# Expert gather of a hybrid decoder block: sixteen u rows in front, eleven slots, repeated v rows left out in thirty columns

## The chip, the cores and the metric

The kernel runs on all 8 cores of one Trainium2 chip. Each core computes 32 of the 256 output tokens with its own copy of the program; the cores exchange nothing. The metric is the time on the device in microseconds, that of the slowest core.

## The reference, cut to what matters

One decoder layer: RMSNorm, a combined projection, two parallel mixers (sparse attention and a state-space mixer), a gated merge, an output projection, and then a channel mixer that looks up experts. Only the last one is touched:

```python
def peer_ffn(h, w_q, sub_keys, u, v):
    q = (h @ w_q).reshape(B, S, PEER_HEADS, 2, PEER_D_KEY // 2)
    s = jnp.einsum('bshcd,hckd->bshck', q, sub_keys)
    s_top, i_top = lax.top_k(s, PEER_TOPK)                 # 16 of 128 keys, twice
    cand = s_top[..., 0, :, None] + s_top[..., 1, None, :]
    cand_idx = i_top[..., 0, :, None] * 128 + i_top[..., 1, None, :]
    best_s, best_pos = lax.top_k(cand.reshape(B, S, PEER_HEADS, -1), PEER_TOPK)
    experts = jnp.take_along_axis(cand_idx.reshape(...), best_pos, axis=-1)
    gate = jax.nn.softmax(best_s, axis=-1)
    act = gelu(jnp.einsum('btd,bthkd->bthk', h, u[experts]))
    return jnp.einsum('bthk,bthkd->btd', gate * act, v[experts])
```

For each token and each of 8 heads, 16 of 16,384 experts are chosen; an expert is a row of u and a row of v, 2,048 floats or 8 KB each. A core has 32 x 8 x 16 = 4,096 choices. The output is x + this sum, then a final RMSNorm.

## The kernel before

**Weights.** SyncE streams 1 MB pieces of the weights into `ring`, nine slots of 128 x 2048 floats (`SLOTS`), in the order `STREAM`; a slot is loaded again when the piece in it was used (`piece_used`). The last 16 pieces are `wqa` and `wqb`, the query weights of the expert lookup, for heads 0 to 3 and 4 to 7.

**Choosing.** The choices stand in 32 columns (`EXPERTS`): partition p is (head of four, token of 32), a column is one of 16 choices of the first or the second half of the heads (`PASSES` = 2). VectorE scores and chooses in `best_keys`, `best_pairs` and `experts_of` (`expert_ready`), once for each half; the second half comes between the first dot products. `diag_of_ids` puts the numbers on a diagonal, TensorE spreads them to all partitions (`spread_ids`, L745), and ScalarE keeps them in `ids_all` (`keep_ids`, L903 in the trace, `ids_kept`).

**Gathering.** GpSimd issues the gathers in the order of the list `gathers`: `LEAD` = 8 columns of u, then v0, u8, v1, u9 and so on. A gather is an indirect DMA of 128 rows (L892 for whole ones, L887 for those with rows left out, L881 for the quarters of the last). Gather number m goes into slot m of nine in turn, so it waits for the use of gather m - 9: `u_used` for a column of u, `v_used` for one of v.

**Using.** `u_dot` (VectorE, L1659) multiplies a column of u rows with the token's h and sums; ScalarE makes the gelu (`act_of`, L1111). The weight of a choice, gelu times gate, becomes a 128 x 32 matrix (`pick`) with which TensorE adds the v rows into banks 0 and 1 (`add_rows`, L799). For columns 0 to 4 that matrix is written straight away (`pick_own`, L1667).

**Repeated v rows.** In columns 5 to 29 (`PLAIN` = 5, `SHARED` = 30) a v row is fetched only where its expert stands for the last time. For column e: `compare` (VectorE, L1620, L1621) marks where the numbers of columns e to 29 equal that of the partition, into one of four buffers `equal`; `count_equal` (ScalarE, L1129) counts the marks; `row_or_none` (VectorE, L1627) makes a row number out of bounds where the count is over one, and the gather leaves that row out; `weight_parts` (ScalarE, L1119 to L1122) cuts the weight into three bf16 parts and `share_out` (VectorE, L1636) spreads them; `push` (TensorE, L787, one matmul for each column from e to 29) adds the weight to every later place of the same expert, in banks 2 to 7 with five columns each (`sum_ap`); `pick_sum` (VectorE, L1646, L1647) makes the matrix of column e from its sum. The gather of v rows of column e waits for `row_or_none`, and `add_rows` for `pick_sum`.

**Order.** Every engine's order is written out by hand. VectorE, for e from 5 to 29: `compare(e)`, `u_dot(e + 2)`, `share_out(e)`, `row_or_none(e)`, `pick_sum(e - 4)`. ScalarE: the count of e, then gelu and parts of e + 2. TensorE: `add_rows(0)`, the second spread, `add_rows(1)`, `add_rows(2)`, `push(5)` and on, from then on `push(e + 3)` ahead of `add_rows(e)`. `pick_sum(e)` waits for the pushes up to column e + 3. After the last v rows come the squares, the final norm and the store.

## Time and profile before

| | us |
|---|---|
| time, median of 3 runs (lowest, highest) | 783.32 (781.53, 784.10) |
| the profiled execution | 783.01 |
| its span, slowest core (core 2) | 781.3 |
| spans of the other cores | 777.8 to 780.9 |
| TensorE busy, share of the span | 583.3, 75% |
| VectorE busy | 363.3, 47% |
| ScalarE busy | 254.5, 33% |
| DMA, MB moved and mean GB/s | 258.32 MB, 331 GB/s |

The profile is of one execution. The weights are streamed until about 586 us; what follows is the expert lookup. Times in the rows are microseconds from the start of the core's span unless marked ns. A line number is that of the kernel before.

### The profile page before, as it was taken

How to read it: one execution, taken by the hardware profiler on the slowest of the kernel's cores; microseconds unless marked ns; L12 is line 12 of the kernel's file. 1: busy time of each engine (PE TensorE's matmuls, PEld its weight loads, DVE VectorE, ACT ScalarE, POOL GpSimd, SP SyncE). 2: the span in 40 equal slices, each digit the busy share in tenths (PEclk: the TensorE clock that was granted, in tenths of full speed). 3: DMA queues.
4: the chain of work that ended last, by engine and by line, in shares of the span. 5: the costliest groups of instructions: out<-in, count | busy, mean ns of one | idle time of the engine just before them, and what ended most of it. 6: DMA issues, size and time to landing. Idle time of an engine off the chain costs nothing.

```text
span 781.3 us, 11275 instructions; the slowest of 8 cores (777.8 to 781.3 us)
## 1 busy us (share of the span) xinstructions
PE 583.3 (75%) x4732; PEld 374.6 (48%) x4732; DVE 363.3 (47%) x645; ACT 254.5 (33%) x444; POOL 99.6 (13%) x84
## 2 busy tenths in 40 slices
PE   4799999999899999999996656665661454554355
PEld 3587878766568887887772200101220133221112
DVE  4834581535536564744541100001068689656641
ACT  3523231341425634322331100000212399744320
POOL 1200000000000000000000000000044268533230
PEclk9899999999999999999997755555676668555555
DMA  8999999999999999999999999999989999999995
GB/s 267 338 337 338 336 341 341 331 344 335 340 344 336 331 342 343 338 335 337 340 345 337 336 338 341 341 334 335 344 296 316 344 307 338 340 343 328 329 346 197
DMA packets 36689, 258.32 MB, mean 331 GB/s; under 512 B 4563, under 2 KB 4567, under 8 KB 5763
## 3 DMA queue, kind: packets, MB, share of 16 engines
q1 hardware_dynamic: 26784, 191.77, 72.4%
q0 software_dynamic: 9664, 65.30, 24.9%
q8 instruction: 37, 0.61, 0.3%
q10 hardware_dynamic: 192, 0.55, 0.3%
q14 instruction: 12, 0.10, 0.0%
HBM read 260.25 MB, written 0.26 MB: 333 GB/s over the span
## 4 chain that ended last, share of the span: by engine, by line
DMA 46%; PE 39%; issue 4%; DVE 4%; POOL 3%; ACT 3%; SPq 0%; POOLq 0%; DVEq 0%
PE bank L376 21%; DMA ring_sb<-peer_v,v_rows_sb 8%; PE bank L417 8%; DMA ring_sb<-w_bs 6%; DMA ring_sb<-peer_v,expert_sb 5%; DMA ring_sb<-w_bn 4%; DMA ring_sb<-w_wo 4%; DMA ring_sb<-w_wqa 3%; DMA ring_sb<-w_wqb 3%; DMA ring_sb<-w_b 3%; DMA ring_sb<-w_wink 3%; DMA ring_sb<-w_v 3%; POOL ring_sb L892 2%; DMA ring_sb<-w_x 2%; PE bank L393 1%
## 5 line engine op out<-in xcount | busy, mean ns | idle before, releaser
L1208 DVE TENSOR_TENSOR ring_lo_sb<-ring_sb,w_hi_sb 128x2048 fp32r<-128x2048 f32 x44 | 100.8, 2292 | 166.1 <-ACT w_hi_sb L903 165.8
L903 ACT ACTIVATE w_hi_sb<-ring_sb 128x2048 fp32r<-128x2048 f32 x44 | 84.1, 1911 | 187.6 <-DMA ring_sb<-w_x 80.6
L799 PE MATMUL bank<-ring_sb,g_row_sb 128*32 128x256 f32 x496 | 54.3, 581 | 94.2 <-DMA ring_sb<-peer_v,v_rows_sb 58.3
L417 PE MATMUL bank<-ring_sb,late_sb 128*32 128x512 f32 (+1 forms) x512 | 82.0, 766 | 47.4 <-DMA ring_sb<-w_wo 17.1
L376 PEld LDWEIGHTS bank<-h_hi_sb,w_hi_sb 128*128 128x128 f32 x576 | 71.5, 192 | 35.8 <-issue 29.7
L376 PE MATMUL bank<-h_hi_sb,w_hi_sb 128*128 128x256 f32 x576 | 78.8, 290 | 7.7 <-ACT w_hi_sb L903 6.2
L1659 DVE CUSTOM_DVE_ANT_0 ring_sb<-ring_sb,kT_sb 128x2048 f32<-128x2048 f32 x32 | 73.2, 2286 | 8.2 <-DMA ring_sb<-peer_u,expert_sb 8.0
L376 PE MATMUL bank<-h_lo_sb,w_hi_sb 128*128 128x256 f32 x576 | 75.8, 285 | 0.0
L892 POOL DMA_INDIRECT ring_sb<-peer_u,expert_sb x32 | 51.1, 1596 | 188.2 <-DVE expert_sb L1586 161.2
L376 PE MATMUL bank<-h_hi_sb,ring_lo_sb 128*128 128x256 f32 x576 | 74.9, 283 | 0.0
L799 PEld LDWEIGHTS bank<-ring_sb,g_row_sb 128*32 128x32 f32 x496 | 17.5, 147 | 116.1 <-DMA ring_sb<-peer_v,v_rows_sb 67.9
L376 PEld LDWEIGHTS bank<-h_lo_sb,w_hi_sb 128*128 128x128 f32 x576 | 72.6, 194 | 0.0
L376 PEld LDWEIGHTS bank<-h_hi_sb,ring_lo_sb 128*128 128x128 f32 x576 | 71.7, 192 | 0.0
L417 PEld LDWEIGHTS bank<-ring_sb,late_sb 128*32 128x32 f32 x512 | 16.0, 142 | 110.3 <-DMA ring_sb<-w_wo 41.1
L417 PE MATMUL bank<-ring_sb,h_end_sb 128*32 128x512 f32 x512 | 63.0, 599 | 0.0
L863 POOL DMA_DIRECT2D late_sb<-row_par x1 | 0.5, 521 | 380.8 <-PE bank L376 380.8
L1129 ACT ACTIVATE kT_sb<-equal_sb 128x3200 bf16<-128x3200 bf16 (+24 forms) x25 | 39.6, 1585 | 27.8 <-DVE equal_sb L1621 24.6
L887 POOL DMA_INDIRECT ring_sb<-peer_v,v_rows_sb x25 | 27.7, 1110 | 60.1 <-DVE dot_sb L1659 35.2
L787 PEld LDWEIGHTS bank<-shares_sb,equal_sb 128*128 128x128 bf16 x325 | 22.0, 126 | 23.2 <-issue 22.4
L787 PE MATMUL bank<-shares_sb,equal_sb 128*128 128x96 bf16 x325 | 26.8, 257 | 5.5 <-DVE shares_sb L1636 5.4
L1393 DVE SCALAR_TENSOR_TENSOR conv_buf_sb<-bank,given_sb,conv_buf_sb 128x255 f32<-128x255 f32 (+2 forms) x60 | 28.9, 482 | 2.1
L1646 DVE TENSOR_REDUCE g_row_sb<-bank 128x32 f32<-128x96 f32 x25 | 6.4, 257 | 39.9 <-PE bank L787 39.6
(285 smaller groups left out, 622.8 us busy)
## 6 DMA issues: line engine op xcount, KB each, us to landing
ring_sb<-w_mg SPq DMA_DIRECT2D x32, 1024.0 KB, 16.7
ring_sb<-w_q SPq DMA_DIRECT2D x16, 1024.0 KB, 12.9
ring_sb<-w_z SPq DMA_DIRECT2D x16, 1024.0 KB, 19.3
ring_sb<-w_x SPq DMA_DIRECT2D x16, 1024.0 KB, 16.3
ring_sb<-w_bn SPq DMA_DIRECT2D x16, 1024.0 KB, 22.6
ring_sb<-w_bs SPq DMA_DIRECT2D x16, 1024.0 KB, 26.4
ring_sb<-w_wo SPq DMA_DIRECT2D x16, 1024.0 KB, 26.0
ring_sb<-w_v SPq DMA_DIRECT2D x8, 1024.0 KB, 23.3
```

What stands on the lines that cost most here:

```text
L376: mm = pe.matmul(bank[o % 2][:, 0:S], w[:, k * P:(k + 1) * P], x[:, k * S:(k + 1) * S], start=(part == 0 and k == 0), stop=(part == 2 and ...
L393: mm = pe.matmul(bank[st][:, :], x[:, kt * S + st * P:kt * S + (st + 1) * P], w[:, k * 512:(k + 1) * 512], start=(quarter == 0 and part == ...
L417: mm = pe.matmul(b[j * OWN:(j + 1) * OWN, 0:cols], lhs(kt), w[:, at:at + cols], start=(kt == 0), stop=(kt == KT - 1 and kind not in bias_r ...
L787: mm = pe.matmul(sum_ap(later), equal[e % EQUALS][:, (later - e) * P:(later - e + 1) * P], share_ap(e), start=(e == PLAIN and later % 5 == ...
L799: mm = pe.matmul(bank[h][j * OWN:(j + 1) * OWN, 0:S].rearrange("p (q c) -> p q c", q=2), pick_ap(e), by_block[:, h, j], start=False, stop= ...
L887: pool.indirect_dma_start(slot_ap(n), None, a["peer_v"], bass.IndirectOffsetOnAxis(ap=v_rows[:, e:e + 1], axis=0), bounds_check=NKEY * NKE ...
L892: pool.indirect_dma_start(slot_ap(n), None, a["peer_" + kind], bass.IndirectOffsetOnAxis(ap=expert[:, e:e + 1], axis=0))\
L903: return act.activation(out, x, ACT.Copy)
L1129: act.activation(unread[:, 0:n], equal[e % EQUALS][:, 0:n], ACT.Copy, accum_out=count[:, e:e + 1])\
L1208: v.tensor_tensor(lo_ap(n), slot_ap(n), hi_of(m).bitcast(F32), ALU.subtract).then_inc(lo_ready, 1)
L1393: ins = v.scalar_tensor_tensor(out[:, back:S], u[:, 0:S - back], w(CONV - 1 - back), out[:, back:S], ALU.mult, ALU.add)
L1659: v.tensor_tensor_reduce(out=slot_ap(n), in0=slot_ap(n), in1=h_rep, scale=1.0, scalar=0.0, op0=ALU.mult, op1=ALU.add, accum_out=dot[:, e:e ...
```

## The change

The front of the gather list grows from 8 to 16 columns of u (`LEAD`). There are eleven places for gathers instead of nine (`ROUND`, `home`): the ring's nine, and the first half of `tok`, which holds the first diagonal of numbers until it is spread, and `vtok`, which holds the sub keys until the key scores are made. Repeated v rows are left out in columns 0 to 29 instead of 5 to 29, so compare, count, parts, shares, push and sum are done for five more columns, and `pick_own` only for the last two. VectorE's dot product in the loop is that of column e + 7 instead of e + 2 (`AHEAD`), and the sum made at the end of a turn is that of e - 5 instead of e - 4; it waits until the pushes have reached the end of its bank of five columns (`bank_end`). TensorE spreads the second half of the numbers before any v rows, pushes five columns first, and then stays five to nine columns ahead of the v rows; a push waits no longer for a pick. ScalarE weighs columns 4 and 5 before it keeps the second half of the numbers.

```diff
--- before.py
+++ after.py
@@ -65,8 +65,10 @@
 SMALL = SH + 3 * HEADS
 QUARTERS, QUARTER = 4, 512
 SHARED = EXPERTS - 2
-PLAIN = 5
-LEAD = 8
+ROUND = 11
+LEAD = 16
+AHEAD = 7
+BLOCKS = 5
...
@@ -271,7 +273,7 @@
         unread = top.bitcast(BF16)
 
         landed = [sem(f"landed{k}") for k in range(SLOTS)]
-        gathered = [sem(f"gathered{k}") for k in range(SLOTS)]
+        gathered = [sem(f"gathered{k}") for k in range(ROUND)]
...
@@ -322,15 +324,24 @@
 
         def sum_ap(e):
 
-            return bank[2 + e // 5][:, (e % 5) * PARTS * OWN:(e % 5 + 1) * PARTS * OWN]
+            return bank[2 + e // BLOCKS][:, (e % BLOCKS) * PARTS * OWN:(e % BLOCKS + 1) * PARTS * OWN]
 
         def gather_no(kind, e):
 
-            return N_STREAM + gathers.index((kind, e))
-
-        def gather_round(n):
-
-            return (n - N_STREAM) // SLOTS + 1
+            return gathers.index((kind, e))
+
+        def home(m):
+
+            k = m % ROUND
+            return slot_ap(N_STREAM + k) if k < SLOTS else (tok[:, 0:PIECE], vtok[:, :])[k - SLOTS]
+
+        def wait_gathered(eng, m):
+
+            eng.wait_ge(gathered[m % ROUND], 16 * (m // ROUND + 1))
+
+        def bank_end(e):
+
+            return (e // BLOCKS + 1) * BLOCKS
 
 
         @block.sync
@@ -779,51 +790,43 @@
                               x2_row[:, h * S:(h + 1) * S], start=True, stop=False)
             def push(e):
 
-                pe.wait_ge(ev("equal_made"), e - PLAIN + 1)
-                pe.wait_ge(ev("shares_made"), e - PLAIN + 1)
-                if e >= PLAIN + 4:
-                    pe.wait_ge(ev("picked"), e - 3)
+                pe.wait_ge(ev("equal_made"), e + 1)
+                pe.wait_ge(ev("shares_made"), e + 1)
                 for later in range(e, SHARED):
                     mm = pe.matmul(sum_ap(later), equal[e % EQUALS][:, (later - e) * P:(later - e + 1) * P], share_ap(e),
-                                   start=(e == PLAIN and later % 5 == 0), stop=True, skip_group_check=True)
+                                   start=(e == 0 and later % BLOCKS == 0), stop=True, skip_group_check=True)
                 mm.then_inc(ev("pushed"), 1)
 
             def add_rows(e):
 
-                n = gather_no("v", e)
-                pe.wait_ge(gathered[n % SLOTS], 16 * gather_round(n))
+                m = gather_no("v", e)
+                wait_gathered(pe, m)
                 pe.wait_ge(ev("picked"), e + 1)
-                by_block = slot_ap(n).rearrange("p (h q j c) -> p h j q c", h=2, q=2, j=J)
+                by_block = home(m).rearrange("p (h q j c) -> p h j q c", h=2, q=2, j=J)
                 for h in range(2):
                     for j in range(J):
                         mm = pe.matmul(bank[h][j * OWN:(j + 1) * OWN, 0:S].rearrange("p (q c) -> p q c", q=2),
                                        pick_ap(e), by_block[:, h, j], start=False, stop=False)
                 mm.then_inc(ev("v_used"), 1)
 
-            add_rows(0)
             spread_ids(1)
-            add_rows(1)
-            add_rows(2)
-            push(PLAIN)
-            add_rows(3)
-            push(PLAIN + 1)
-            add_rows(4)
-            push(PLAIN + 2)
-            for e in range(PLAIN, EXPERTS - 1):
-                if e + 3 < SHARED:
-                    push(e + 3)
+            pushes = 0
+            for e in range(EXPERTS - 1):
+                while pushes < min(e + BLOCKS + min(e // 4, 4), SHARED):
+                    push(pushes)
+                    pushes += 1
                 add_rows(e)
 
 
             def last_quarter(q):
 
                 e = EXPERTS - 1
-                n = gather_no("v", e) + q
-                pe.wait_ge(gathered[n % SLOTS], 16 * gather_round(n))
+                m = gather_no("v", e)
+                wait_gathered(pe, m + q)
                 for j in range(J):
                     at = q * QUARTER + j * P
                     mm = pe.matmul(bank[q // 2][j * OWN:(j + 1) * OWN, (q % 2) * P:(q % 2 + 1) * P],
-                                   pick_ap(e), slot_ap(gather_no("v", e))[:, at:at + P],
+                                   pick_ap(e), home(m)[:, at:at + P],
                                    start=False, stop=(q % 2 == 1))
                 mm.then_inc(ev("quarter_done"), 1)
 
@@ -863,35 +866,40 @@
             pool.dma_start(norm_rows, a["row_par"][:, 2 * COLS:]).then_inc(ev("norms_in"), 16)
             pool.wait_ge(ev("m_ready"), ST)
             pool.dma_start(sub_keys[:, :], a["sub_keys"]).then_inc(ev("sub_keys_in"), 16)
+            def wait_home_free(m):
+                if m < SLOTS:
+                    pool.wait_ge(piece_used, N_STREAM + m - SLOTS + 1)
+                elif m == SLOTS:
+                    pool.wait_ge(ev("ids_spread"), 4)
+                elif m == SLOTS + 1:
+                    pool.wait_ge(ev("key_scores"), PASSES)
+                else:
+                    last_kind, last = gathers[m - ROUND]
+                    pool.wait_ge(ev("u_used" if last_kind == "u" else "v_used"), last + 1)
+
             for m, (kind, e) in enumerate(gathers):
-                n = N_STREAM + m
                 if kind == "u" and e % TOPK == 0:
                     pool.wait_ge(ev("expert_ready"), e // TOPK + 1)
-                if m < SLOTS:
-                    pool.wait_ge(piece_used, n - SLOTS + 1)
-                else:
-                    last_kind, last = gathers[m - SLOTS]
-                    pool.wait_ge(ev("u_used" if last_kind == "u" else "v_used"), last + 1)
+                wait_home_free(m)
                 if (kind, e) == ("v", EXPERTS - 1):
                     pool.wait_ge(ev("last_rows_ready"), 1)
                     for q in range(QUARTERS):
                         if q > 0:
-                            last_kind, last = gathers[m + q - SLOTS]
-                            pool.wait_ge(ev("u_used" if last_kind == "u" else "v_used"), last + 1)
...
+                elif kind == "v" and e < SHARED:
+                    pool.wait_ge(ev("v_rows_ready"), e + 1)
+                    pool.indirect_dma_start(home(m), None, a["peer_v"],
                                             bass.IndirectOffsetOnAxis(ap=v_rows[:, e:e + 1], axis=0),
                                             bounds_check=NKEY * NKEY - 1, oob_is_err=False)\
-                        .then_inc(gathered[n % SLOTS], 16)
+                        .then_inc(gathered[m % ROUND], 16)
                 else:
-                    pool.indirect_dma_start(slot_ap(n), None, a["peer_" + kind],
+                    pool.indirect_dma_start(home(m), None, a["peer_" + kind],
...
 
 
         @block.scalar
@@ -1124,14 +1132,14 @@
 
             def count_equal(e):
 
-                act.wait_ge(ev("equal_made"), e - PLAIN + 1)
+                act.wait_ge(ev("equal_made"), e + 1)
                 n = (SHARED - e) * P
                 act.activation(unread[:, 0:n], equal[e % EQUALS][:, 0:n], ACT.Copy, accum_out=count[:, e:e + 1])\
                    .then_inc(ev("counted"), 1)
 
             def weigh(e):
                 act_of(e)
-                if PLAIN <= e < SHARED:
+                if e < SHARED:
                     weight_parts(e)
 
             for e in range(4):
@@ -1139,12 +1147,14 @@
             act.wait_ge(ev("choice_in"), 2)
             act.activation(choice_gate[:, TOPK:2 * TOPK], choice_gate[:, TOPK:2 * TOPK], ACT.Exp)\
                .then_inc(ev("choice_exp"), 1)
+            weigh(4)
+            weigh(5)
             keep_ids(1)
-            for e in range(4, PLAIN + 2):
-                weigh(e)
-            for e in range(PLAIN, SHARED):
+            weigh(6)
+            for e in range(SHARED):
                 count_equal(e)
-                weigh(e + 2)
+                if e + AHEAD < EXPERTS:
+                    weigh(e + AHEAD)
 
...@@ -1611,11 +1621,11 @@
 
             def compare(e):
 
-                if e == PLAIN:
+                if e == 0:
                     v.wait_ge(ev("ids_kept"), 4 * PASSES)
-                if e >= PLAIN + EQUALS:
-                    v.wait_ge(ev("pushed"), e - PLAIN - EQUALS + 1)
-                    v.wait_ge(ev("counted"), e - PLAIN - EQUALS + 1)
+                if e >= EQUALS:
+                    v.wait_ge(ev("pushed"), e - EQUALS + 1)
+                    v.wait_ge(ev("counted"), e - EQUALS + 1)
                 n = (SHARED - e) * P
                 st(v.tensor_scalar(equal[e % EQUALS][:, 0:n], ids_all[:, e * P:e * P + n], id_f[:, e:e + 1], None, ALU.is_equal))
                 v.tensor_tensor(equal[e % EQUALS][:, 0:P], equal[e % EQUALS][:, 0:P], tri_short[:, :], ALU.mult)\
@@ -1623,15 +1633,15 @@
 
             def row_or_none(e):
 
-                v.wait_ge(ev("counted"), e - PLAIN + 1)
+                v.wait_ge(ev("counted"), e + 1)
                 v.scalar_tensor_tensor(v_rows[:, e:e + 1], count[:, e:e + 1], float(NKEY * NKEY), id_low[:, e:e + 1],
                                        ALU.mult, ALU.add).then_inc(ev("v_rows_ready"), 1)
 
             def share_out(e):
 
-                v.wait_ge(ev("parts_ready"), e - PLAIN + 1)
-                if e >= PLAIN + 4:
-                    v.wait_ge(ev("pushed"), e - PLAIN - 3)
+                v.wait_ge(ev("parts_ready"), e + 1)
+                if e >= 4:
+                    v.wait_ge(ev("pushed"), e - 3)
                 part = parts[:, e * PARTS:(e + 1) * PARTS]
                 v.tensor_tensor(share_ap(e).rearrange("p (n t) -> p n t", n=PARTS),
                                 same[:, 0:OWN].unsqueeze(1).broadcast_to([P, PARTS, OWN]),
@@ -1639,8 +1649,8 @@
 
             def pick_sum(e):
 
-                v.wait_ge(ev("pushed"), min(e + 4, SHARED) - PLAIN)
-                v.wait_ge(ev("counted"), e - PLAIN + 1)
+                v.wait_ge(ev("pushed"), bank_end(e))
+                v.wait_ge(ev("counted"), e + 1)
                 if e >= PICKS:
                     v.wait_ge(ev("v_used"), e - PICKS + 1)
                 st(v.tensor_reduce(pick_ap(e), sum_ap(e).rearrange("p (n t) -> p t n", n=PARTS), AX.X, ALU.add))
@@ -1654,9 +1664,9 @@
 
             def u_dot(e):
 
-                n = gather_no("u", e)
-                v.wait_ge(gathered[n % SLOTS], 16 * gather_round(n))
-                v.tensor_tensor_reduce(out=slot_ap(n), in0=slot_ap(n), in1=h_rep, scale=1.0, scalar=0.0,
+                m = gather_no("u", e)
+                wait_gathered(v, m)
+                v.tensor_tensor_reduce(out=home(m), in0=home(m), in1=h_rep, scale=1.0, scalar=0.0,
                                        op0=ALU.mult, op1=ALU.add, accum_out=dot[:, e:e + 1]).then_inc(ev("u_used"), 1)
 
             def pick_own(e):
@@ -1673,28 +1683,24 @@
             v.wait_ge(ev("h_rep_kept"), J)
             u_dot(0)
             u_dot(1)
-            pick_own(0)
             best_keys(1)
             u_dot(2)
-            pick_own(1)
             best_pairs()
             u_dot(3)
-            pick_own(2)
             experts_of(1)
             diag_of_ids(1)
             u_dot(4)
-            pick_own(3)
             u_dot(5)
-            pick_own(4)
             u_dot(6)
-            for e in range(PLAIN, SHARED):
+            for e in range(SHARED):
                 compare(e)
-                u_dot(e + 2)
+                if e + AHEAD < EXPERTS:
+                    u_dot(e + AHEAD)
                 share_out(e)
                 row_or_none(e)
-                if e >= PLAIN + 4:
-                    pick_sum(e - 4)
-            for e in range(SHARED - 4, SHARED):
+                if e >= BLOCKS:
+                    pick_sum(e - BLOCKS)
+            for e in range(SHARED - BLOCKS, SHARED):
                 pick_sum(e)
             for e in range(SHARED, EXPERTS):
                 pick_own(e)
```

## Rows read from the trace of the kernel before

**Rows 1.** The page: GB/s of 40 slices, a DMA queue, pushes of TensorE.

```profile
GB/s 267 338 337 338 336 341 341 331 344 335 340 344 336 331 342 343 338 335 337 340 345 337 336 338 341 341 334 335 344 296 316 344 307 338 340 343 328 329 346 197
...
q0 software_dynamic: 9664, 65.30, 24.9%
...
L787 PE MATMUL bank<-shares_sb,equal_sb 128*128 128x96 bf16 x325 | 26.8, 257 | 5.5 <-DVE shares_sb L1636 5.4
```

**Rows 2.** Stretches of core 2: us, length, busy (x instructions) by engine, PEclk, DMA share, GB/s.

```profile
575.00:580.00 5.00, 4.34 (x34) 1.50 (x31) 2.97 (x5) 0.18 (x1) 4.39 (x3) 0.62 0.72 262
625.00:630.00 5.00, 3.23 (x41) 2.31 (x37) 3.76 (x7) 4.80 (x11) 2.11 (x3) 0.50 0.98 297
630.00:635.00 5.00, 3.19 (x40) 1.96 (x32) 4.21 (x7) 4.81 (x10) 2.20 (x2) 0.66 0.95 285
635.00:640.00 5.00, 2.21 (x39) 1.44 (x39) 4.24 (x7) 4.81 (x10) 4.39 (x3) 1.00 0.96 303
630.70:663.80 33.10, 16.30 (x235) 11.12 (x227) 29.36 (x59) 31.16 (x72) 27.04 (x15) 0.80 1.00 328
663.80:774.00 110.20, 54.66 (x505) 24.45 (x509) 57.77 (x136) 44.99 (x135) 37.27 (x35) 0.53 0.97 332
```

**Rows 3.** Chain that ended last, core 2: start us, us, what.

```profile
778.26 0.55 DVE late_sb L1715
```

**Rows 4.** Timeline of GpSimd, core 2: start us, us, line, what, idle before and releaser.

```profile
593.29 0.94 POOL L892 DMA_INDIRECT ring_sb<-peer_v,expert_sb  x1 [0.30 <-issue]
...
612.55 2.96 POOL L892 DMA_INDIRECT ring_sb<-peer_u,expert_sb  x1 [7.90 <-DVE dot_sb L1659]
...
623.55 1.51 POOL L892 DMA_INDIRECT ring_sb<-peer_u,expert_sb  x1 [6.79 <-DVE dot_sb L1659]
```

**Rows 5.** Core 7: two stretches of one microsecond, and a gather in GpSimd's timeline.

```profile
621.00:622.00 1.00, 0.00 (x0) 0.00 (x0) 1.00 (x2) 0.90 (x5) 0.65 (x1) 0.50 0.22 90
622.00:623.00 1.00, 0.00 (x0) 0.00 (x0) 1.00 (x1) 1.00 (x1) 0.00 (x0) 0.50 0.81 147
...
620.14 1.51 POOL L892 DMA_INDIRECT ring_sb<-peer_u,expert_sb  x1 [6.47 <-DVE dot_sb L1659]
```

**Rows 6.** Timeline of ScalarE, core 2.

```profile
618.63 0.60 ACT L903 ACTIVATE mT_sb<-bank 128x512 int16<-128x512 f32 x1 [0.36 <-PE bank L745]
...
625.11 2.85 ACT L1129 ACTIVATE kT_sb<-equal_sb 128x3200 bf16<-128x3200 bf16 x1
...
627.97 0.19 ACT L1111 ACTIVATE act_row_sb<-dot_sb 128x1 f32<-128x1 f32 x1
...
629.75 2.75 ACT L1129 ACTIVATE kT_sb<-equal_sb 128x3072 bf16<-128x3072 bf16 x1
```

**Rows 7.** Timeline of VectorE, core 2.

```profile
609.99 2.28 DVE L1659 CUSTOM_DVE_ANT_0 ring_sb<-ring_sb,kT_sb 128x2048 f32<-128x2048 f32 x1
...
620.78 0.30 DVE L1667 TENSOR_SCALAR g_row_sb<-const_sb,act_row_sb,choice_gate_sb 128x32 f32<-128x32 f32 x1 [6.07 <-ACT act_row_sb L1111]
...
623.20 1.05 DVE L1620 TENSOR_SCALAR equal_sb<-mT_sb,id_f_sb 128x3200 bf16<-128x3200 int16 x1
624.28 0.23 DVE L1621 TENSOR_TENSOR equal_sb<-equal_sb,tri_short_sb 128x128 bf16<-128x128 bf16 x1
624.42 2.28 DVE L1659 CUSTOM_DVE_ANT_0 ring_sb<-ring_sb,kT_sb 128x2048 f32<-128x2048 f32 x1
...
628.09 0.16 DVE L1627 SCALAR_TENSOR_TENSOR v_rows_sb<-count_sb,id_low_sb 128x1 int32<-128x1 f32 x1 [1.21 <-ACT kT_sb L1129]
...
645.64 0.26 DVE L1646 TENSOR_REDUCE g_row_sb<-bank 128x32 f32<-128x96 f32 x1
```

**Rows 8.** Timeline of TensorE, core 2: the second spread.

```profile
613.32 5.27 PE L745 MATMUL bank<-tok_sb,const_sb 128*128 128x512 f32 x8
```

**Rows 9.** Second choice of experts, VectorE, cores 0 and 2.

```profile
606.73 0.17 DVE L1586 SCALAR_TENSOR_TENSOR expert_sb<-kT_sb 128x16 int32<-128x16 f32 x1
...
605.78 0.18 DVE L1586 SCALAR_TENSOR_TENSOR expert_sb<-kT_sb 128x16 int32<-128x16 f32 x1
```

10 lines of the change are left out of this document (4 added, 6 removed).

## The prediction

> **What bounds the kernel now.** I read the page's slices first: from the second slice to the last but one the core's DMA engines move 329 to 346 GB/s, with dips to 296, 316 and 307 in the part that gathers experts [rows 1]. The kernel is a stream of 258 MB through a pipe of about 340 GB/s, so a time is won by moving fewer bytes or by never letting the pipe run dry, and lost by letting it run dry. Then the stretches of the last 200 us: 262 GB/s in 575 to 580 (nothing asked for yet), 297, 285 and 303 GB/s in 625 to 640, and 332 GB/s on average from 663.8 us to the last byte at 774 [rows 2]. The chain that ended last goes through the last gathers and 7 us of final work, its last vector instruction at 778.3 [rows 3]. That ending is not changed.
>
> How deep is the pipe's queue? GpSimd issues a gather as soon as the slot's last reader is done, so its waits name that reader. On core 2 the gather of u11 was issued at 623.55, after 6.8 us of waiting for a dot product, and data then came at 285 to 303 GB/s for 15 us [rows 2, 4]: against 340 that is (43 + 55 + 37) x 5 / 340 = 2.0 us lost. On core 7 the same wait let the pipe run empty: share 0.22 in 621 to 622, back at 0.81 in the microsecond after, where the gather was issued at 620.14 [rows 5]. That gives me a price that I need below: from the issue of a gather to its data, 2.1 us. The bound is thus the bytes, and where it is not, the consumers' order of work (VectorE and ScalarE) that frees slots.
>
> **Part 1, bytes.** The software queue carried 65.30 MB [rows 1]; 64 gathers of 1.0486 MB, 1.05 MB of sub keys and 0.04 MB of small rows are 68.20 MB, so 2.90 MB or 354 rows of 8 KB are left out now, in columns 5 to 29. A row of column e is left out if the same expert stands again in a later shared column, so its chance goes with the (29 - e) columns behind it and half its own: the sum of 29.5 - e is 312.5 over columns 5 to 29 and 137.5 over 0 to 4. So the change leaves out 354 x 0.44 = 156 rows more, 1.28 MB, at 340 GB/s **3.8 us less**. Below nothing it can't be.
>
> **Part 2, the added work.** Five more columns go through compare (VectorE), count (ScalarE), parts (ScalarE), shares, row number and sum (VectorE) and push (TensorE). A column costs ScalarE the count, 2.85 us at 25 blocks of 128 and 2.75 at 24, so 0.107 a block and 3.4 at 30, and 1.8 us for gelu and parts (from 627.97 to the next count at 629.75) [rows 6]. Together 5.2 us for column 0, and 0.11 less for each column after. VectorE has compare 1.2 + 0.2, dot product 2.3, and 0.2 to 0.7 for shares, row number and, from the sixth column on, the sum [rows 7]: it can't begin the next compare before this column's count has ended, which makes 4.9 us. **ScalarE sets the pace.** TensorE gets 140 matmuls more, 0.08 us of busy time and 0.26 of duration each, so 12 to 36 us, while it is idle for 1.8 to 2.8 us of every 5 in this stretch; they cost nothing by themselves [rows 1, 2]. Its rows in PSUM are unchanged in size (six banks hold 30 blocks), and the five pick_own steps that VectorE loses, 0.2 us each, are all it gets back.
>
> **Part 3, what is moved.** Sixteen u rows are in front, so the first v gather is number 16 instead of 8, and it now needs a count, which needs all experts' numbers on all partitions. Eleven slots instead of nine let the u gathers up to number 15 go out early: number 11 needs dot product 0, number 15 dot product 4. Both extra slots are free well before the second choice at 605.8, which stands behind the key scores and the first spread [rows 9]. So the starved place of now, 623.55, goes: number 15 can be issued at 611.5, when dot product 4 has ended (it now starts at 609.99 and loses three picks of 0.2) [rows 7]. The cost comes later. A dot product now runs only once per column, seven ahead of it, so u7 + e is used in column e, at ScalarE's pace, while the ring wants them freed at the pipe's pace.
>
> I walk it through for core 2.
> - Dot products 4, 5, 6 end at 611.7, 613.9 and 616.1.
> - ScalarE does gelu and parts for 4 and 5 before it keeps the second half of the numbers: until 615.7. TensorE has had the spread's first two products ready (it needs no v row first any more; the spread of eight took 5.3 us) [rows 8]. The four copies, 0.6 us each, of which the last two wait for their products for some 0.4 us as the last now does, take 3.2 us: 618.9, where the last now ends at 619.2 [rows 6].
> - Compare 0 ends at 620.4, where compare 5 now ends at 624.5 [rows 7]. Gelu and parts of 6 are done by 620.7.
> - Eight columns take 8 x 5.2 - 0.107 x 28 = 38.6 us, so column 8 starts its count at 659.3. Dot product 15, in column 8, ends at 661.4; number 14, one column before, at 656.9; 13 at 652.3.
> - With eleven slots gather 24 (v4) needs dot product 13, gather 25 (u20) number 14, and gather 26 (v5) number 15. So v5 is issued at 661.4 and its data starts at 663.5.
>
> What does the pipe have until then? In the kernel of now the gathers from number 16 on are 48 x 128 - 354 = 5,790 rows, 47.4 MB. 36.6 of them move from 663.8 on and 10.8 before, at 328 GB/s [rows 2], so number 16 begins at 630.8; with the change the first sixteen are as many bytes, and end at the same time or a little before. Numbers 16 to 25 are five u rows of 3.1 us and five v gathers with 484 rows of 640, 11.7 us: 27 us of data, until 657.5. **So the pipe stands idle for about 6 us between 645 and 663.5.** From v5 on it goes again: columns are down to 4.2 us, with a pair of gathers in each that is worth 5.5 us, so the backlog grows and no later wait reaches the path. The sums that wait for whole banks hold v0 until the sum of column 5, at 649 (count 5 begins at 645.6 and takes 2.9), so it is used by 651; u21, which needs its slot, isn't due before 662.
>
> **The sum, core 2.** From v5 on there are 4,509 rows, 36.94 MB (108 of v5, 11 u gathers, 24 v gathers less 335 rows, two whole ones; the shares by column as in part 1). At the 332 GB/s of now over the same stretch [rows 2] that is 111.3 us: last byte at 774.8, against 774.0. In other words 3.8 us of bytes and some 1.4 us of the thin queue are won, 6 are lost. All 156 rows lie in v0 to v4, ahead of the gather that waits: they only lengthen the idle time.
>
> **The slowest core.** The end is now set by the chain of dot products, so by who chooses last: core 0 has its second choice at 606.73, core 2 0.95 us earlier at 605.78 (its compare of column 5 waited for other things) [rows 9]. Core 0 also leaves out some 18 rows less, 0.4 us. So core 0 ends at 774.8 + 1.35 = 776.2, 2.2 us behind core 2 of now. For the thin queue behind 663.5 I add 0.8 (between nothing and the 2.0 us lost in 625 to 640, below the middle, as the backlog grows at once). Span 781.3 + 3.0 = 784.3; the profiled execution took 783.01 with a span of 781.3, 1.7 outside: **786.0 us**. That execution lies 0.3 below the median of 783.32, about what can be measured of this kernel, 0.3% or 2.3 us.
>
> **The Trainium skill against the rows.** GpSimd takes 0.94 us for a gather where VectorE is idle, and 2.96 at 612.55 beside VectorE's work [rows 4]. "SBUF — State Buffer", section "SBUF: two separate sides", says that GpSimd can't write its descriptors while VectorE holds the port that both share in a fast mode, and blocks for that whole instruction. The compares are the fast ones, 3,840 elements instead of 3,200; by this rule the gather of v5 could be 2 us later, and the sum 788. I keep it inside the range. "DMA: Bandwidth & Descriptors", section "Anatomy of one DMA — SWDGE (gpsimd) path", gives a fixed 2.0 us for such a DMA, mostly completion; core 7's row has 2.1 before the data flows, so by the page the restart would be cheaper, and the sum 784.5.
>
> **Rivals.**
> - *The pipe never runs dry* (faster). For it: eleven slots, and compares that start 4 us earlier than now. Against it: the walk above. It decides if dot product 15 ends by 655.4, for which a column has to cost 4.1 us on average instead of 4.8. Then 783.0 - 3.8 - 1.0 (half of the thin queue's loss) = 778.2.
> - *Gains and idle time cancel* (same). Restart in 1 us, copies and first columns 1 us quicker, full rate behind it: 786.0 - 1.1 - 1.0 - 0.8 = 783.1.
> - *Bank by bank* (slower). v0 is held until the sum of column 5; if the pushes 0 to 4, 30 matmuls or 2.5 us each at first, and what stands behind them in TensorE's order bring that behind 662, then u21 and all behind it wait for a column: 4 to 5 us, 790.5. It decides if v0 is used over 11 us later than I have it; that TensorE has nothing else to do then speaks against it.
> - *The five columns leave out little* (not what it says). The best choices may repeat more rarely than the later ones. In the forecast that changes nothing, for the reason just given; with a pipe that never runs dry it gives 778.2 + 3.8 = 782.0.
>
> **Chances.** Forecast 786.0, its own range 783.5 to 788.5: 0.52. Never dry 0.20, cancel 0.15, bank by bank 0.08, little left out beside a full pipe 0.05. The forecast's own range lies across the bound at 785.7, with 0.18 of its 0.52 below. Faster by over 0.3% (below 781.0): 0.20. Within: 0.15 + 0.05 + 0.18 = 0.38. Slower: 0.34 + 0.08 = 0.42. The range goes from the first rival, 778, to the third, 790.5.
>
> **What would show it.** The stretch 645 to 665 with a DMA share clearly under 0.95 and some 6 us missing, GpSimd waiting there for dot products; counts on ScalarE back to back from 620 to 660 with compare 8 near 659; last gather issued at 745 instead of 761; software queue near 64.0 MB; cores 0 and 2 the slowest. It is wrong if the pipe is full throughout (first rival), if the first v row is used much later than 650 (third), or if the rate behind 665 is above 340.

## The result and the profile after

| | before | after |
|---|---|---|
| device time, median | 781.8 us (781.23 to 784.1, run beside it) | 790.36 us (789.28 to 790.83) |
| ratio to before | | 1.0100, 95% interval 1.0084 to 1.0116 |
| span of the profiled execution | 781.3 us (core 2) | 789.1 us (core 6) |
| spans of the eight cores | 777.8 to 781.3 us | 784.8 to 789.1 us |

The change makes the kernel 1.0% slower, 8 us where 3 were forecast. The page of the slowest core of after, core 6: span, slices (19.7 us each), software queue, counts and pushes.

```profile
span 789.1 us, 11655 instructions; the slowest of 8 cores (784.8 to 789.1 us)
...
GB/s 275 337 343 345 331 336 344 339 335 338 341 347 344 328 339 342 343 341 331 340 341 340 337 335 348 343 337 340 333 286 341 296 284 211 302 346 340 341 317 212
...
q0 software_dynamic: 9664, 64.39, 24.5%
...
L1137 ACT ACTIVATE kT_sb<-equal_sb 128x3840 bf16<-128x3840 bf16 (+29 forms) x30 | 55.4, 1846 | 6.6 <-DVE equal_sb L1631 6.5
L796 PE MATMUL bank<-shares_sb,equal_sb 128*128 128x96 bf16 x465 | 35.9, 254 | 23.0 <-DVE shares_sb L1646 23.0
```

Up to 610 us the slices are much like those of [rows 1], but for one (341 where before has 316); behind that, where before has one dip (307 GB/s), after has 296, 284, 211 and 302, four slices in a row. The windows of core 6 show where in them the pipe is thin (columns: busy time and count of each engine, granted clock, share of the DMA engines, GB/s).

```profile
620.00:645.00 25.00, 10.60 (x116) 9.02 (x114) 18.73 (x27) 23.20 (x46) 8.38 (x6) 0.57 0.86 279
645.00:685.00 40.00, 22.06 (x310) 15.15 (x310) 35.91 (x75) 38.21 (x85) 21.98 (x14) 0.76 0.79 248
...
625.00:630.00 5.00, 2.56 (x30) 2.37 (x30) 3.66 (x7) 4.81 (x10) 2.00 (x2) 0.50 0.48 162
...
655.00:660.00 5.00, 2.42 (x46) 1.62 (x42) 4.08 (x9) 4.81 (x11) 1.70 (x2) 1.00 0.52 182
660.00:665.00 5.00, 3.40 (x39) 2.31 (x39) 4.44 (x11) 4.74 (x14) 0.73 (x1) 0.66 0.67 246
665.00:670.00 5.00, 3.40 (x67) 2.62 (x71) 4.71 (x10) 4.72 (x12) 4.18 (x3) 1.00 0.52 159
...
667.30:685.00 17.70, 8.58 (x128) 5.52 (x126) 17.02 (x37) 16.90 (x40) 15.26 (x9) 0.82 0.94 281
...
685.00:778.00 93.00, 52.12 (x509) 23.30 (x513) 48.04 (x131) 36.65 (x105) 37.13 (x32) 0.61 0.99 338
...
626.00:627.00 1.00, 1.00 (x16) 1.00 (x15) 0.32 (x2) 0.97 (x4) 0.00 (x0) 0.50 0.52 205
627.00:628.00 1.00, 1.00 (x14) 0.86 (x11) 0.96 (x2) 0.87 (x5) 0.30 (x1) 0.50 0.10 41
628.00:629.00 1.00, 0.07 (x1) 0.00 (x0) 1.00 (x2) 0.97 (x3) 0.81 (x1) 0.50 0.06 25
629.00:630.00 1.00, 0.00 (x0) 0.00 (x0) 1.00 (x1) 1.00 (x1) 0.88 (x1) 0.50 0.73 147
610.50:614.00 3.50, 3.50 (x4) 1.16 (x4) 3.50 (x3) 1.20 (x5) 1.09 (x1) 0.56 1.01 349
617.30:620.80 3.50, 3.48 (x4) 1.18 (x4) 0.00 (x0) 1.06 (x2) 0.00 (x0) 0.55 0.97 363
```

The pipe is all but empty from 627 to 629, runs at 0.6 of its rate between 655 and 670 (196 GB/s on average), and is full only behind 685. (The last two lines are read further down.) The same core in the kernel before, over the same two stretches:

```profile
620.00:645.00 25.00, 13.36 (x158) 8.57 (x158) 20.85 (x37) 23.42 (x53) 16.82 (x11) 0.64 0.95 315
645.00:685.00 40.00, 21.09 (x256) 12.99 (x252) 30.41 (x65) 29.47 (x73) 24.17 (x17) 0.67 1.00 340
```

This closes the account of core 6. Up to 685 us before has moved 315 x 25 + 340 x 40 = 21.5 MB there and after 16.9 MB. The saved rows are 65.50 - 64.39 = 1.1 MB of the difference of 4.6; the other 3.5 MB are time that the pipe stood thin or idle, 10.3 us at 340 GB/s. Core 6's span went from 779.1 to 789.1 us, so the thin and idle time accounts for it. The other cores of after show the same: 247 to 260 GB/s between 645 and 685 where all of before had 339 to 342.

Who keeps the pipe waiting is seen on GpSimd's timeline of core 6 (start, duration, and in brackets the idle time before it and what ended it; L900 gathers u rows, L895 v rows).

```profile
612.91 2.75 POOL L900 DMA_INDIRECT ring_sb<-peer_u,expert_sb  x1 [7.89 <-DVE dot_sb L1669]
627.70 1.11 POOL L895 DMA_INDIRECT ring_sb<-peer_v,v_rows_sb  x1 [12.04 <-DVE v_rows_sb L1637]
...
650.16 0.94 POOL L900 DMA_INDIRECT ring_sb<-peer_u,expert_sb  x1 [2.62 <-DVE dot_sb L1669]
655.68 1.49 POOL L895 DMA_INDIRECT ring_sb<-peer_v,v_rows_sb  x1 [4.58 <-DVE dot_sb L1669]
659.79 0.94 POOL L900 DMA_INDIRECT ring_sb<-peer_u,expert_sb  x1 [2.62 <-DVE dot_sb L1669]
665.21 1.59 POOL L895 DMA_INDIRECT ring_sb<-peer_v,v_rows_sb  x1 [4.47 <-issue]
```

From u15 at 612.91 nothing is issued for 12 us, until the first column's row number is there. From v3 at 645.98 on each gather (v3, u19, v4, u20, v5) waits for the dot product of one column, so that the queue behind the pipe stays close to empty. VectorE's rows of core 6 give the moments:

```profile
659.44 0.08 DVE L1669 DVE_READ_ACCUMULATOR2_ANT dot_sb<- 128x1 f32 x1
...
661.74 2.28 DVE L1669 CUSTOM_DVE_ANT_0 ring_sb<-ring_sb,kT_sb 128x2048 f32<-128x2048 f32 x1
663.95 0.08 DVE L1669 DVE_READ_ACCUMULATOR2_ANT dot_sb<- 128x1 f32 x1
```

Dot product 14 ends at 659.52 and u20 goes out at 659.79; number 15 ends at 664.03 (663.95 + 0.08) and v5 goes out at 665.21. The kernel before has such waits too (6.79 us at 623.55 [rows 4], and 4.13 at 673.27 on core 2), but with enough issued ahead of them: in every stretch of 10 us from 640 to 700 that core moves 336 GB/s or more.

What precedes the 12 us is on ScalarE of core 6: gelu and parts for columns 4 and 5, then the copies of the experts' numbers (mT_sb, from TensorE's product), then the first counts.

```profile
616.69 1.07 ACT L911 ACTIVATE mT_sb<-bank 128x512 int16<-128x512 f32 x2
619.44 0.60 ACT L911 ACTIVATE mT_sb<-bank 128x512 int16<-128x512 f32 x1 [1.68 <-PE bank L756]
620.88 0.60 ACT L911 ACTIVATE mT_sb<-bank 128x512 int16<-128x512 f32 x1 [0.84 <-PE bank L756]
...
623.16 3.39 ACT L1137 ACTIVATE kT_sb<-equal_sb 128x3840 bf16<-128x3840 bf16 x1
...
628.33 3.28 ACT L1137 ACTIVATE kT_sb<-equal_sb 128x3712 bf16<-128x3712 bf16 x1
...
661.85 2.55 ACT L1137 ACTIVATE kT_sb<-equal_sb 128x2816 bf16<-128x2816 bf16 x1
```

One column costs 628.33 - 623.16 = 5.17 us, as forecast (5.2); but the copies take from 616.69 to 621.48, 4.8 us, where I had 3.2. They wait for TensorE, whose products of the spread are these.

```profile
610.49 3.52 PE L756 MATMUL bank<-tok_sb,const_sb 128*128 128x512 f32 x4 [17.14 <-DVE tok_sb L1618]
617.32 3.52 PE L756 MATMUL bank<-tok_sb,const_sb 128*128 128x512 f32 x4 [3.32 <-ACT mT_sb L911]
```

Four products in 3.52 us, at a granted clock of 0.56 and 0.55 (the windows 610.5 to 614 and 617.3 to 620.8 above); the kernel before did eight in 5.27 us [rows 8].

The end of the kernel is as before: the data of v30, the last whole gather, is used at 780.09 (before, on core 2, 772.46), and the last vector instruction begins 5.8 us behind that in both, at 785.89 (before 778.26).

### The profile page after: what moved, and what is told of

The parts are those of the page before. It is cut to its first block, busy times and chain, and to the rows that moved or that the text cites. A ratio compares the mean times of both kernels' runs of the same rounds, so it can differ in the third digit from the quotient of the medians.

```text
span 789.1 us, 11655 instructions; the slowest of 8 cores (784.8 to 789.1 us)
## 1 busy us (share of the span) xinstructions
PE 594.2 (75%) x4872; PEld 383.0 (49%) x4872; DVE 371.5 (47%) x670; ACT 276.0 (35%) x484; POOL 99.7 (13%) x84
## 2 busy tenths in 40 slices
DMA packets 36691, 257.44 MB, mean 326 GB/s; under 512 B 4674, under 2 KB 4678, under 8 KB 5874
## 3 DMA queue, kind: packets, MB, share of 16 engines
q0 software_dynamic: 9664, 64.39, 24.5%
## 4 chain that ended last, share of the span: by engine, by line
DMA 43%; PE 39%; ACT 6%; DVE 6%; issue 3%; POOL 1%; DVEq 0%; POOLq 0%
PE bank L387 21%; PE bank L428 8%; DMA ring_sb<-w_wo 7%; DMA ring_sb<-peer_v,v_rows_sb 6%; DMA ring_sb<-w_wqb 4%; DMA ring_sb<-peer_v,expert_sb 4%; DMA ring_sb<-w_wqa 3%; DMA ring_sb<-w_bn 3%; DMA ring_sb<-w_bs 3%; DMA ring_sb<-w_b 3%; DMA ring_sb<-w_wink 3%; DMA ring_sb<-w_v 3%; ACT kT_sb L1137 3%; DMA ring_sb<-w_x 3%; PE bank L404 1%
## 5 line engine op out<-in xcount | busy, mean ns | idle before, releaser
L808 PE MATMUL bank<-ring_sb,g_row_sb 128*32 128x256 f32 x416 | 43.8, 562 | 40.5 <-DMA ring_sb<-peer_v,v_rows_sb 33.5
L1669 DVE CUSTOM_DVE_ANT_0 ring_sb<-ring_sb,kT_sb 128x2048 f32<-128x2048 f32 x27 | 61.6, 2287 | 21.3 <-DMA ring_sb<-peer_u,expert_sb 21.1
L900 POOL DMA_INDIRECT ring_sb<-peer_u,expert_sb x27 | 44.6, 1653 | 189.1 <-PE bank L428 165.0
L1137 ACT ACTIVATE kT_sb<-equal_sb 128x3840 bf16<-128x3840 bf16 (+29 forms) x30 | 55.4, 1846 | 6.6 <-DVE equal_sb L1631 6.5
L796 PE MATMUL bank<-shares_sb,equal_sb 128*128 128x96 bf16 x465 | 35.9, 254 | 23.0 <-DVE shares_sb L1646 23.0
L796 PEld LDWEIGHTS bank<-shares_sb,equal_sb 128*128 128x128 bf16 x465 | 31.1, 125 | 39.4 <-issue 33.1
L808 PEld LDWEIGHTS bank<-ring_sb,g_row_sb 128*32 128x32 f32 x416 | 14.5, 144 | 60.0 <-DMA ring_sb<-peer_v,v_rows_sb 41.5
L895 POOL DMA_INDIRECT ring_sb<-peer_v,v_rows_sb x25 | 28.5, 1141 | 52.2 <-DVE v_rows_sb L1637 31.4
L756 PE MATMUL bank<-tok_sb,const_sb 128*128 128x512 f32 x16 | 11.5, 869 | 20.5 <-DVE tok_sb L1618 17.1
## 6 DMA issues: line engine op xcount, KB each, us to landing
ring_sb<-w_mg SPq DMA_DIRECT2D x32, 1024.0 KB, 17.2
```

The source lines that it names most:

```text
L756: pe.matmul(bank[6 + n % 2][:, :], ones, ids_diag[p][:, c * 512:(c + 1) * 512], start=True, stop=True)\
L796: mm = pe.matmul(sum_ap(later), equal[e % EQUALS][:, (later - e) * P:(later - e + 1) * P], share_ap(e), start=(e == 0 and later % BLOCKS = ...
L808: mm = pe.matmul(bank[h][j * OWN:(j + 1) * OWN, 0:S].rearrange("p (q c) -> p q c", q=2), pick_ap(e), by_block[:, h, j], start=False, stop= ...
L895: pool.indirect_dma_start(home(m), None, a["peer_v"], bass.IndirectOffsetOnAxis(ap=v_rows[:, e:e + 1], axis=0), bounds_check=NKEY * NKEY - ...
L900: pool.indirect_dma_start(home(m), None, a["peer_" + kind], bass.IndirectOffsetOnAxis(ap=expert[:, e:e + 1], axis=0))\
L1137: act.activation(unread[:, 0:n], equal[e % EQUALS][:, 0:n], ACT.Copy, accum_out=count[:, e:e + 1])\
```

## The experiments

All of them compute the reference's output in full. They were run in four groups (1 to 4, 5 to 8, 9 to 11, and 12), in which the kernel before took 782.7, 780.5, 795.5 and 793.9 us, so only ratios to the before of the same group are compared. A ratio of 1.0100 is about +7.8 us. A window in the text is that of the run's slowest core; where it is held against after, the same core of after is named.

**1. Dot products nine ahead of their column instead of seven.** If u rows used at ScalarE's pace are the cause, this alone should undo the loss.

```diff
             u_dot(6)
+            u_dot(7)
+            u_dot(8)
             for e in range(SHARED):
                 compare(e)
-                if e + AHEAD < EXPERTS:
-                    u_dot(e + AHEAD)
+                if e + AHEAD + 2 < EXPERTS:
+                    u_dot(e + AHEAD + 2)
```

> VectorE makes two dot products more (7 and 8) before its first compare, where it now idles for about 4.5 us, and that of column e + 9 in the loop instead of e + 7; ScalarE's order is unchanged. Theory (dot products at ScalarE's column pace hold the slots, so the pipe runs dry until v5 goes out): dot product 15 comes two columns, 9 us, earlier; of the 11 us that the slowest core's pipe lacks in 645 to 685 us some 6 to 8 return: 782 to 785 us. Rival (the sums that wait bank by bank hold the slots): v0 is used as late as before, 789 to 791. Rival (the added gathers are limited by the counts alone, which give the v rows' numbers): 788 to 790.

Measured: 781.29 us, ratio 0.9970 (0.9949 to 0.9991), 10 us less than after and a little more than the 6 to 8 us expected. Its windows (core 2, the slowest), and behind them the second window of core 2 in after:

```profile
620.00:645.00 25.00, 11.35 (x135) 10.65 (x136) 19.32 (x31) 24.00 (x47) 12.66 (x8) 0.50 0.86 278
645.00:685.00 40.00, 22.57 (x326) 14.55 (x323) 36.82 (x75) 38.14 (x86) 28.40 (x18) 0.79 0.99 325
...
645.00:685.00 40.00, 24.81 (x328) 16.47 (x329) 36.81 (x79) 38.12 (x87) 23.95 (x15) 0.72 0.86 258
```

The second stretch is nearly full again, 325 GB/s against 258, with no column made cheaper and no byte less. (325 - 258) x 40 / 340 = 7.9 us, most of the gain. The first stretch is as poor as on core 2 of after (283 GB/s): another cause, which lies ahead of the first count.

**2. The 156 rows fetched again.** The index list of columns 0 to 4 is the full one, all else as in after.

```diff
                     pool.wait_ge(ev("v_rows_ready"), e + 1)
+                    rows = expert if e < 5 else v_rows
...
-                                            bass.IndirectOffsetOnAxis(ap=v_rows[:, e:e + 1], axis=0),
+                                            bass.IndirectOffsetOnAxis(ap=rows[:, e:e + 1], axis=0),
```

> The v rows of columns 0 to 4 are all fetched, though still after their counts; the sums give the repeated ones a weight of zero, so the output is the same. 1.0 to 1.3 MB more per core. Theory (all of these rows lie ahead of the gather that waits, so they only fill idle time): same as the changed kernel, 789.8 to 791.2. Rival (the bytes left out are worth their transfer time wherever they lie): 3.0 to 3.8 us more, 793.5 to 794.

Measured: 790.38 us, ratio 1.0095 (1.0067 to 1.0123): the time of after. The window on core 5, the slowest here:

```profile
645.00:685.00 40.00, 22.10 (x301) 14.40 (x302) 36.81 (x75) 38.14 (x86) 22.73 (x16) 0.71 0.87 274
```

Its queue carried 65.50 MB, 1.06 more than core 5 in after (64.44), and the rate of 645 to 685 is 274 GB/s instead of the 247 of that core, which is 1.08 MB more in the same 40 us. The rows fit into the time in which the pipe waited. The saving of this change is worth nothing as it stands.

**3. Sums one by one.** The sum of column e waits for the pushes up to column e + 3, not for a whole bank of columns, and v rows are used earlier.

```diff
                 pe.wait_ge(ev("shares_made"), e + 1)
+                if e >= 4:
+                    pe.wait_ge(ev("picked"), e - 3)
...
-                v.wait_ge(ev("pushed"), bank_end(e))
+                v.wait_ge(ev("pushed"), min(e + 4, SHARED))
...
-                if e >= BLOCKS:
-                    pick_sum(e - BLOCKS)
-            for e in range(SHARED - BLOCKS, SHARED):
+                if e >= 4:
+                    pick_sum(e - 4)
+            for e in range(SHARED - 4, SHARED):
```

> The waiting for a whole bank is undone: the sum of column e is made in column e + 4 once the pushes up to e + 3 are done, and a push waits for the pick four columns back, as in the kernel before. Theory (ScalarE's pace and the dot products decide): v0 is used one column earlier and nothing waits for it, so 789.5 to 791.5. Rival (bank by bank holds the v slots and so the u gathers behind): 3 to 5 us faster, 785 to 787.

Measured: 790.61 us, ratio 1.0099 (1.0077 to 1.0121). The edit did what it should: on core 3, v0 is used 26.0 us after the first count and not 28.5. The time doesn't change, so the rival "bank by bank" falls. In after itself TensorE used v0 at 651.63 on core 6, where I had 651.

**4. ScalarE slower by 0.9 us in each of the first eight columns.** Two copies of 256 elements that nobody needs, ahead of the count.

```diff
                 n = (SHARED - e) * P
+                if e < 8:
+                    for n in range(2):
+                        st(copy(unread[:, 3840:4096], equal[e % EQUALS][:, 0:256]))
+                n = (SHARED - e) * P
                 act.activation(unread[:, 0:n], equal[e % EQUALS][:, 0:n], ACT.Copy, accum_out=count[:, e:e + 1])\
```

> ScalarE makes two more small copies, 0.3 to 0.45 us each, ahead of each of the first eight counts: 5 to 7 us more on ScalarE until dot product 15, nothing else changed. Theory (ScalarE's column pace sets when v5 goes out, and everything behind v5 is bytes): the whole of it reaches the end, 795 to 798. Rival (VectorE's own order or the pipe decides, ScalarE has slack): under 2 us, 790 to 792.5.

Measured: 798.24 us, ratio 1.0202 (1.0173 to 1.0231), 0.0102 or 8.0 us above after. The cost of the pair and of a column, on ScalarE of core 3:

```profile
623.42 0.85 ACT L911 ACTIVATE kT_sb<-equal_sb 128x256 bf16<-128x256 bf16 x2
624.30 3.40 ACT L1141 ACTIVATE kT_sb<-equal_sb 128x3840 bf16<-128x3840 bf16 x1
...
629.48 0.85 ACT L911 ACTIVATE kT_sb<-equal_sb 128x256 bf16<-128x256 bf16 x2
630.36 3.30 ACT L1141 ACTIVATE kT_sb<-equal_sb 128x3712 bf16<-128x3712 bf16 x1
```

A column is now 6.06 us against 5.17, 0.89 more, and 8 x 0.89 = 7.1 us. What is added to ScalarE's eight columns comes out at the end one for one, as far as the intervals let one tell. Together with the first experiment this shows the chain that sets the time: ScalarE's column, the dot product behind it, the slot, the gather.

**5. After with nine slots.**

```diff
-ROUND = 11
+ROUND = 9
```

(The two extra places are then not used, and their two waits are left out with them.)

> The changed kernel with nine places for gathers instead of eleven; everything else as changed. Theory (dot product 15 frees the place that the pipe waits for): with nine places that dot product frees the place of gather 24 (v4) instead of 26 (v5), so one v gather of 100 rows and one of u, 5.5 us, come on top behind it: 795 to 797.5 us. Rival (the places were never short, the counts alone delay the v gathers): 789.5 to 791.5.

Measured: 795.34 us, ratio 1.0211 (1.0183 to 1.0240), 0.0111 or 8.7 us above after by the ratios, where 4.6 to 7.1 were expected above it. GpSimd's row of core 0, the slowest, shows the mechanism:

```profile
662.34 1.22 POOL L895 DMA_INDIRECT ring_sb<-peer_v,v_rows_sb  x1 [4.09 <-DVE dot_sb L1669]
```

This is v4, 0.8 us after dot product 15. On core 0 of after the gather that waits for dot product 15 is v5, at 663.56, and v4 was out at 654.04. So with nine slots one gather of v and one of u come on top behind the same wait. The sign is right; the size is 1.6 us above the upper bound, and no run explains that part.

**6. Before with eleven slots.** The two regions alone, with eight u rows in front, as before.

```diff
+ROUND = 11
...
-            return N_STREAM + gathers.index((kind, e))
+            return gathers.index((kind, e))
+        def home(m):
+            k = m % ROUND
+            return slot_ap(N_STREAM + k) if k < SLOTS else (tok[:, 0:PIECE], vtok[:, :])[k - SLOTS]
```

> The kernel before with eleven places for gathers instead of nine, nothing else changed. Theory (its GpSimd waits of 6 to 8 us for dot products at 612 to 624 us let the pipe run thin or empty, 2.0 to 3.5 us by core): with two more places those gathers go out 9 us earlier, 1 to 2.5 us faster than before, 780.3 to 781.7 us where before is 782.7. Rival (the pipe's queue was deep enough, the low rates there have another cause): no change, 782.3 to 783.1.

Measured: 780.64 us beside 780.53, ratio 0.9999 (0.9989 to 1.0009). A miss. The thin stretch is filled (core 2, the slowest):

```profile
625.00:630.00 5.00, 3.67 (x54) 2.46 (x51) 4.16 (x8) 4.74 (x12) 3.04 (x2) 0.74 0.99 333
630.00:635.00 5.00, 2.21 (x41) 1.42 (x39) 4.21 (x7) 4.74 (x12) 3.03 (x3) 1.00 0.99 308
635.00:640.00 5.00, 1.89 (x22) 1.70 (x22) 4.29 (x8) 4.74 (x13) 3.65 (x3) 0.78 0.98 324
```

333, 308 and 324 GB/s stand where 297, 285 and 303 stood [rows 2], 1.2 us by their sum, and nothing of it arrives in the time. The 1.4 us that my forecast booked as won from the thin queue are not there; 1.2 us are 0.15% of the time, outside the interval. The trace shows where they go. On core 2 most bytes are through by 766: the four stretches of 2 us from 764 to 772 have 250, 98, 33 and 27 GB/s, where the kernel before still moves 342, 332, 283 and 295. Yet the data of v30 is used only at 770.24, 2.2 us before the 772.46 of the kernel before, and 1.3 of these lie between the groups of runs (781.8 and 780.5 us for the same kernel). What the fuller queue wins is waited for again at the end, at a DMA share of 0.24 to 0.07. Why some of the data comes so late isn't shown.

**7. The second half of the numbers kept first.** ScalarE copies them before gelu and parts of columns 4 to 6, and these move behind the counts.

```diff
-            weigh(4)
-            weigh(5)
             keep_ids(1)
-            weigh(6)
             for e in range(SHARED):
                 count_equal(e)
-                if e + AHEAD < EXPERTS:
-                    weigh(e + AHEAD)
+                if e + 4 < EXPERTS:
+                    weigh(e + 4)
```

> ScalarE keeps the second half of the experts' numbers ahead of gelu and parts of columns 4 and 5, and gelu and parts run four columns ahead in the loop instead of seven. The work in all is the same. Theory (late copies of the numbers and the slow products between them held the first count back by about 2.5 us against what I had worked out): first count 3 to 4 us earlier, one table load of 1.3 us later, dot product 15 about 2 us earlier, 788 to 789 us where the changed kernel is at 790.4. Rival (the first count is held back by something else, such as the diagonal on VectorE): 790 to 791.

Measured: 785.53 us, ratio 1.0068 (1.0049 to 1.0087), 2.5 us below after. On core 1, the slowest, v0 goes out at 620.59 where the same core of after had 624.14, and v5 at 659.55 where it had 661.64; 1.4 us of the earlier start are lost in the first column, which takes 6.6 us with a table load in it. Its windows:

```profile
620.00:645.00 25.00, 9.91 (x116) 8.95 (x114) 18.57 (x29) 24.00 (x45) 10.51 (x8) 0.50 0.91 306
645.00:685.00 40.00, 24.27 (x333) 16.62 (x333) 37.35 (x78) 38.00 (x91) 24.89 (x16) 0.80 0.78 253
```

Core 1 of after had 305 and 260 GB/s: the stretch behind 645 is as poor as ever. v5 is 2.1 us earlier, as expected, and the time 2.5 us shorter, a little more than the 1.4 to 2.4 expected.

**8. Eighteen u rows in front, dot products eleven ahead.** If both causes are right, two more u rows cover the 12 us before the first row number, and dots eleven ahead (dots 7 to 10 before the loop) free the slots in time.

```diff
-LEAD = 16
+LEAD = 18
...
-            u_dot(6)
+            for e in range(6, 11):
+                u_dot(e)
             for e in range(SHARED):
                 compare(e)
-                if e + AHEAD < EXPERTS:
-                    u_dot(e + AHEAD)
+                if e + 11 < EXPERTS:
+                    u_dot(e + 11)
```

> Eighteen columns of u in front instead of sixteen, and dot products 7 to 10 ahead of the first compare, then that of column e + 11 in the loop. Theory (what is lost with nine ahead, 4 to 5 us, is lost between 620 and 635 us, where the first v gather waits for the first count with nothing else to fetch): u16 and u17 fill that wait with 6 us of data, so 777 to 780 us. Rival (the first compare then comes 4.4 us later and every later v gather with it): 782 to 785.

Measured: 776.70 us, ratio 0.9959 (0.9945 to 0.9974). It beats before by 0.4% and after by 1.4%, 11 us. The slowest core is core 7 (in after it had 291 and 258 GB/s):

```profile
620.00:645.00 25.00, 9.75 (x114) 9.01 (x114) 20.37 (x29) 20.82 (x37) 11.54 (x8) 0.50 0.97 320
645.00:685.00 40.00, 22.96 (x326) 15.99 (x326) 35.68 (x71) 37.92 (x83) 28.73 (x17) 0.78 0.99 333
```

Both stretches are nearly full. Against experiment 1 (0.9970) the ratio is lower by 0.0011 only, and the intervals overlap; sixteen u rows with dots eleven ahead were not run, so what each of the two changes brings isn't shown.

**9. The same with the rows of columns 0 to 4 fetched** (the edit of experiment 2 on top of experiment 8).

> Eighteen u columns in front and dot products eleven ahead, as in the run before with eighteen, but the v rows of columns 0 to 4 are all fetched (the output is the same). The pipe hardly runs dry in that version. Theory (bytes left out count as soon as nothing else makes the pipe wait): now the 1.0 to 1.3 MB cost 2.5 to 3.8 us against the version that leaves them out, so a ratio of 0.999 to 1.001 to the kernel before where that had 0.996. Rival (leaving rows out never pays, as their packets are issued all the same): ratio 0.995 to 0.997.

Measured: ratio 0.9971 (0.9951 to 0.9991), software queue 65.38 MB. A miss: 0.999 to 1.001 was expected, and the result lies next to the rival's range, 0.0012 or about 1 us above experiment 8, with intervals that overlap.

**10 and 11. Eighteen u rows with dots nine and seven ahead**: the loop of experiment 1, and that of after, each with LEAD = 18.

> Eighteen u columns in front, dot products nine ahead instead of eleven. Theory (the front fills the wait for the first count, dot products ahead keep the places coming; v5 is gather 28 and needs dot product 17, here in column 8 near 662 us, with data in the pipe until about 661): 0 to 2 us slower than with eleven ahead, ratio to before 0.996 to 0.9985. Rival (the earlier first compare wins more than the later dot products lose): ratio 0.992 to 0.995.

> The changed kernel with eighteen u columns in front and nothing else: dot products stay seven ahead. Theory (v5, now gather 28, needs dot product 17 in column 10, 8.5 us later than dot product 15, against 6.2 us of data more in front of it): 0.5 to 3 us slower than the changed kernel, ratio to before 1.011 to 1.014. Rival (more u rows in front help by themselves, as they cover the first count): ratio 1.002 to 1.006.

Measured: nine ahead 1.0000 (0.9977 to 1.0022), seven ahead 1.0092 (1.0059 to 1.0125). Nine ahead costs more than expected (0.996 to 0.9985), though its interval reaches into that range. GB/s in 645 to 685 on the slowest core: 283 with nine, 230 with seven, against 333 with eleven; over the eight cores 260 to 304, 206 to 257, and 327 to 333.

```profile
645.00:685.00 40.00, 21.45 (x301) 15.33 (x299) 35.01 (x66) 38.27 (x81) 17.54 (x12) 0.71 0.93 283
```

```profile
645.00:685.00 40.00, 20.62 (x275) 14.80 (x272) 35.12 (x69) 38.29 (x80) 11.81 (x9) 0.67 0.66 230
```

With two more u rows in front the loop has to use them two columns earlier: nine ahead, which gave 0.9970 with sixteen, gives no gain with eighteen. Seven ahead is no better than after, though its stretch 620 to 645 is full (340 GB/s): what was filled ahead is lost behind. The result lies a little below the 1.011 to 1.014 that I expected, and above the 1.002 to 1.006 that a cure by earlier loads alone would give.

**12. Experiment 8 again,** to separate it from experiment 9.

> The same kernel as the one with eighteen u columns in front and dot products eleven ahead, in more rounds, to hold it against the version that keeps the rows of columns 0 to 4. Theory (a row left out is worth its bytes where the pipe is full): ratio to before 0.993 to 0.996, so 1 to 3 us under the version with the rows kept (0.9971). Rival (in these columns they are worth nothing even here, since the pipe still runs thin between 620 and 635 us): ratio 0.9965 to 0.998.

Measured: 789.76 us beside 793.89, ratio 0.9948 (0.9928 to 0.9968), as expected. In two groups of runs the version is 0.4 and 0.5% faster than before. Against the one with all rows (0.9971) that is 0.0023, 1.8 us of the 3.3 that 1.1 MB could give, where experiment 8 had 0.0012. The intervals overlap both times, so what the saved rows bring in a full pipe has the right sign, but neither that it is more than nothing nor its size is shown.

## Why the prediction was right and where it was wrong

- **Bytes.** Right: core 2 carries 64.02 MB now, 1.28 MB less than [rows 1]. That all of it lies ahead of the gather that waits and only lengthens its idle time was right as well (experiment 2).
- **Added work.** Right: a column is 5.17 us on ScalarE, and the eighth count after the first begins 38.7 us after it (623.16 and 661.85), against 38.6. The pushes went from 325 to 465 and 26.8 to 35.9 us and cost nothing seen.
- **The chain that sets the end.** Right, and the main thing: ScalarE's pace frees the u rows, v5 waits for dot product 15 (experiments 1 and 4). So was that the core with the latest choice ends last: core 6 chose at 606.14, the latest of the eight, and not core 0, which is a matter of the execution (core 0 had 606.73 before and 605.26 after).
- **The first count, mis-sized.** The step "The four copies, 0.6 us each, [...] take 3.2 us: 618.9" failed: they took 4.8. I took the last two to wait 0.4 us for their products, as the last now does. They waited 1.68 and 0.84 us. TensorE had stood idle for 17 us and ran the products near its lower level (0.56 and 0.55 granted, where full speed is 2.4 GHz), 0.88 us each against 0.66 [rows 8], and the second four begin only when the first copies have freed their bank. From second choice to first count I had 620.7 - 605.78 = 14.9 us, and it is 623.16 - 606.14 = 17.0 on core 6 and 17.2 on core 2; 1.6 of the 2.1 are the copies, the rest lies ahead of them. Experiment 7 gets 2.5 us back by starting the counts earlier.
- **v5's issue, mis-sized.** Dot product 15 ends at 664.03 and v5 is issued at 665.21, 1.2 us later. I had nothing for it in the sum. Gathers of u follow their dot product by 0.3 us (u20), those of v by 0.8 on this core (v3 at 645.98 after 645.18, v4 at 655.68 after 654.88), so 0.5 of the 0.9 between v5 and u20 is common to these v gathers, and 0.4 is v5's own. GpSimd's row names no releaser for it, and no run isolates either part. The Trainium skill's "SBUF — State Buffer", section "SBUF: two separate sides", says that GpSimd's writing of descriptors is held up while VectorE holds their shared port in a fast mode. The rows don't prove that this is the cause: the longest gathers, 2.75 us at 612.91 here and 2.96 in [rows 4], ran beside a dot product and not a compare, and at 593.29 [rows 4], which I took for an idle VectorE, a short instruction of it began 0.2 us later. With both steps v5's data starts at 667.3 instead of 664.5 (core 0's forecast), 2.8 us late.
- **The pipe before 645, wrong.** I had the first sixteen gathers last until 630.8, and idle time only in 645 to 663.5. Their data ended near 627, and the first v gather was issued at 627.70. Part of the 4 us is that this stream no longer passes the thin stretch of [rows 2], which I had left in it (2.0 us); the rest I can't place. Beside ScalarE's chain this idle time costs nothing in after: what isn't moved in it only shortens the idle time behind it. Where the chain is quicker it may count: experiment 1 leaves it (278 GB/s) and has 0.9970, experiment 8 fills it (320) and has 0.9959, and 0.9948 when run again; the intervals overlap.
- **The thin queue, wrong in both places.** "1.4 us of the thin queue are won" isn't so (experiment 6). And behind v5 I took 0.8 us; after the start of v5's data the pipe needs 18 us to be full again, at 281 GB/s, (338 - 281) x 17.7 / 338 = 3.0 us.
- **The sum.** The span is 789.1 where I had 784.3. Of the 4.8 us, 2.8 are v5's late data, 2.2 the refill behind it, and 0.7 the rows (core 6 carries 0.37 MB more than core 2, I had 18 rows or 0.15 MB for core 0), together 5.7; the rate behind 685, 338 GB/s over 93 us against 335 in the kernel before (core 2, 681.5 to 770), gives 0.8 back. The total of 4,509 rows behind v5 stands, but its parts don't: by the shares of part 1 v5 has 100 rows, not 108, and the 24 v gathers behind it leave out 326, not 335. The direction was the forecast's. The time, 790.36, lies above the forecast's own range (up to 788.5) and 0.14 us inside the whole one, whose upper end was worked out from a rival (bank by bank) that did not happen: that it lies inside is luck.
- **Rivals.** Never dry fell: it needed a column of 4.1 us and had 4.8 on average. Gains and idle time cancel fell by its own conditions: copies and restart were slower, not quicker. Little left out fell by the bytes.
- **Signs.** The thin stretch, the waits for dot products, the counts and the bytes came as said (the eighth count after the first is at 661.85, for 659.3). Two signs did not: the last gather is issued at 761.59 on core 6, about where it was before (760.72) and not at 745, and the slowest cores are 6 and 0, not 0 and 2.

## What to carry to other kernels

Loading more ahead helps only as far as what frees the buffers is moved ahead by as much: with sixteen u rows the dots had to run nine ahead, with eighteen eleven, and pairing sixteen with seven or eighteen with nine or seven cost the whole gain each time. Bytes saved ahead of a wait that starves the pipe were worth nothing here (experiment 2), so ask of every saving whether it lies before or behind the last such wait. For a forecast, walk the chain that frees slots with the durations at the clock that its engines will really have there, and count the refill of the pipe (here 3 us) beside the time for which it stands empty.

## What the runs showed of the hardware

- The eight products of the spread took 7.0 us in two groups of four (core 6 of after, granted clock 0.56 and 0.55, after 17 us in which TensorE did nothing), 5.9 in one go after the same 17 us (core 1 of experiment 7, 0.62; 5.5 to 6.4 on three other cores), and 5.3 in one go behind `add_rows(0)` (core 2 of before, 0.71). In the last the granted clock was 0.50, the lower level of 1.2 GHz, until 616.3 and 0.99 from there on. Splitting the spread made it dearer.
- The same kernel's time moved by more than most changes do: the kernel before took 780.5 to 795.5 us in the four groups of runs, 1.9%, and the 782.7 and the 795.5 of them on one and the same chip. The clock doesn't explain that: cores 0 to 3 had 0.81 both times and spans of 779 and 789 us. The ratio to a changed kernel moved by 0.1% (0.9959 and 0.9948).
- A gather that meets an empty pipe brings its data about 2 us after its issue: v0 was issued at 627.70, and the microseconds from 627 to 630 had 41, 25 and 147 GB/s; on core 7 of before it was 2.1 us [rows 5]. "DMA: Bandwidth & Descriptors" of the Trainium skill, section "Anatomy of one DMA — SWDGE (gpsimd) path", has a fixed 2.0 us for setup and completion together, most of it completion. Here some 2 us pass ahead of the data alone.
- Rows left out of a gather still count as packets: the software queue has 9664 in both kernels, and on core 6 the packets under 512 B went from 4539 to 4674, 135 more, as many as the rows of 8 KB by which its bytes fell (65.50 to 64.39 MB). What time they take, no stretch here shows by itself.
